# Sixteen routed experts: by groups of four with 128 slots, or ranked one by one with 128 or 64 slots

### What is the reference?

```python
scores = jax.nn.sigmoid((xt @ router_w).astype(jnp.float32))
biased = (scores + router_b.astype(jnp.float32)).reshape(T, N_GROUPS, EXPERTS_PER_GROUP)
group_score = lax.top_k(biased, MOE_TOP_K)[0].sum(-1)
best_group = jnp.argmax(group_score, axis=-1).astype(jnp.int32)
in_group = jnp.take_along_axis(biased, best_group[:, None, None], axis=1)[:, 0]
local = lax.top_k(in_group, MOE_TOP_K)[1]
expert_idx = best_group[:, None] * EXPERTS_PER_GROUP + local
gate = jnp.take_along_axis(scores, expert_idx, axis=1)
gate = gate / gate.sum(-1, keepdims=True)
...
def expert_block(args):
    xi, e = args
    return (jax.nn.silu(xi @ w_gate[e]) * (xi @ w_up[e])) @ w_down[e]
```

### Which lines change?

The experts are ranked on the chip by their counts of tokens. Expert 0 has rank 0 and is loaded without routing; the others are ordered by count, and 15 numbers are read into registers of the DMA queue as their loads come up. Ranks 0 to 3 run on all 256 tokens (two units each), ranks 4 to 7 on their own tokens in 128 slots, ranks 8 to 15 in 64 slots each. These last eight run as four pairs: two experts share the 128 partitions of a PSUM bank, one on each half, and multiply the float32 weights as they land, with no split into float16 parts. The order of ranks is `ORDER`. Tokens are gathered by float16 matmuls with a high and a low part of the activations. The loads after rank 0 may also use two slots more in the arena; slots and buffers of high parts are handed out by the time at which they come free. In each layer expert 0's loads are the only ones issued ahead of the routing.

```diff
-PAIR_GROUP = "0TXYAYZZ"
-PAIR_HALF = (0, 1, 1, 0, 0, 1, 0, 1)
...
+ORDER = ((0,), (1,), (2,), (8, 9), (10, 11), (4,), (12, 13), (5,), (14, 15), (6,), (7,), (3,))
+UNITS = [(ranks, t) for ranks in ORDER for t in (range(T) if ranks[0] < 4 else (None,))]
+NU = len(UNITS)
+FEW = [i for i in range(NU) if UNITS[i][1] is None]
+SPLIT_EARLY = {2: 1, 3: 1, 7: 1, 12: 1, 14: 1}
+SPLIT_LATE = {2: 1, 4: 1, 7: 1, 9: 3, 11: 3, 12: 1, 13: 3, 14: 1}
+ROUTE_PE = {"logits": 1, "counts": 2}
+ROUTE_ACT = {"scores": 1, "rows": 2}
+ROUTE_DVE = {"best": 1, "ids": 2, "pairs": 3, "rows": 4, "slots": 5, "gates": 6}
+FILL_GATES, FILL_PAIRS, FILL_SINGLES = 16, 17, 18
+FILLS_UP = {3: (4,), 4: (6,), 5: (16,), 6: (10,), 7: (13,), 10: (18,)}
+FILLS_TURN = {2: (2,), 3: (5,), 4: (7,), 5: (8,), 6: (11,), 7: (14,)}
+FILLS_DOWN = {2: (3,), 5: (9,), 6: (12,), 7: (15, 17)}
+
...
+    if _h < 2 * MOE0:
+        _s, _b = _h % RING, _h % HIS
+    else:
+        _s = min(range(RING + 2 if _late else RING), key=lambda s: (_slot[s], s))
+        _b = min(range(8 if _late else 6 if _key else 4), key=lambda b: (_hi[b], b))
...
+        SLOT_MORE = (arena[:, 9216:11264], arena[:, 20480:22528])
...
+                gate_up(0, 0)
+                gate_up(0, 1)
+                down(0)
+                if gains is not None:
+                    gb(gains)
+                sp.wait_ge(sig("route_dve"), DVE_STEPS * layer + ROUTE_DVE["ids"])
+                for i in range(2, NU + 2):
+                    if i < NU and first_unit(i):
+                        for b in range(2):
+                            for r in UNITS[i][0]:
+                                gate_up(r, b)
+                    if i >= 4 and first_unit(i - 2):
+                        for r in UNITS[i - 2][0]:
+                            down(r)
...
+                def up(i):
+                    ranks, t = UNITS[i]
+                    bank = 4 + i % 2
+                    if i >= 2:
+                        hidden_ready(i - 2)
+                    if is_pair(i):
+                        if i == FEW[0]:
+                            filled(7)
+                        c = 128 * (block_of(i) - 4)
+                        for b in range(2):
+                            w = [loaded(2 * n0 + EXPERT_AT["up", r, b]) for r in ranks]
+                            for k in range(4):
+                                kk = 4 * b + k
+                                for j in range(2):
+                                    ins = pe.matmul(ps[64 * j:64 * j + 64, bank, :], xg_f[:, kk, c + 64 * j:c + 64 * j + 64],
+                                                    w[j][:, k, :], start=(kk == 0), stop=(kk == KD - 1), skip_group_check=True)
+                                    if k == 3:
+                                        ins.then_inc(sig("w_used"), 1)
+                        return
+                    if t is None:
+                        if i == FIRST_SINGLE:
+                            filled(15)
+                        u, c = (xg_hi, xg_lo), slice(P * block_of(i), P * block_of(i) + P)
+                    else:
+                        u, c = (aT_hi, aT_lo), slice(P * t, P * t + P)
+                    for b in range(2):
+                        h = 2 * n0 + EXPERT_AT["up", ranks[0], b]
+                        w_h, w_l = operands(h) if t == 1 else weights(h)
                         for k in range(4):
-                            ins = products(4 + 2 * b + t, aT_hi, aT_lo, 4 * i + k, slice(t * P, (t + 1) * P), w_h, w_l, k)
-                        if t == T - 1:
+                            kk = 4 * b + k
+                            for m, (x, w) in enumerate(((u[0], w_h), (u[0], w_l), (u[1], w_h))):
+                                ins = pe.matmul(ps[:, bank, :], x[:, kk, c], w[:, k, :], start=(kk + m == 0),
...
+                    if is_pair(i):
+                        w = [loaded(2 * n0 + EXPERT_AT["down", r]) for r in ranks]
+                        if few_before(i):
+                            pe.wait_ge(sig("moe_y_lo"), len(FEW) * layer + few_before(i))
+                        for f in range(2):
+                            for h in range(2):
+                                for j in range(2):
+                                    ins = pe.matmul(ps[64 * j:64 * j + 64, 6 + h, :],
+                                                    hT_f[:, i % 2, f * P + 64 * j:f * P + 64 * j + 64],
+                                                    w[j][:, f, h * 512:(h + 1) * 512], start=(f == 0), stop=(f == 1),
+                                                    skip_group_check=True)
...
+                def gather(f):
+
+                    if f >= 2:
+                        filled(f - 2 if f != 8 else 16)
+                    pe.wait_ge(sig("route_dve"), DVE_STEPS * layer + ROUTE_DVE["pairs" if f < 8 else "slots"])
+                    pe.wait_ge(sig("route_dve"), DVE_STEPS * layer + ROUTE_DVE["rows"])
+                    k, c = slice(P * (f % 8), P * (f % 8) + P), slice(512, D) if f < 8 else slice(0, 512)
+                    for x in (x_hi, x_lo):
+                        for t in range(T):
+                            ins = pe.matmul(ps[:, 6 + f % 2, :], x[:, t, k], slot_of[:, t, c], start=(x is x_hi and t == 0),
+                                            stop=(x is x_lo and t == T - 1))
...
+                up(0)
                 pe.wait_ge(sig("ld_router"), 16)
                 router(0)
+                turn_tile(turn, 1)
                 pe.wait_ge(sig("xp_act"), 4 * turn + 4)
                 pe.wait_ge(sig("xp_dve"), 4 * turn + 4)
-                gate_up(0, 1, 0, False, (0,))
-                router(1).then_inc(sig("logits"), 1)
-                gate_up(0, 1, 0, False, (1,))
-                for b in range(3):
-                    empty(b)
-                pe.wait_ge(sig("router_exp"), layer + 1)
+                router(1).then_inc(sig("route_pe"), 1)
                 pe.wait_ge(sig("aT_lo"), 4 * layer + 2)
-                for j in range(NE // 2):
-                    pair(j)
+                up(1)
+                counts()
+                turn_h(0)
+                turn_h(1)
+                pe.wait_ge(sig("route_act"), ACT_STEPS * layer + ROUTE_ACT["scores"])
+                down(0)
+                down(1)
+                fills((0, 1))
+                for i in range(2, NU):
+                    up(i)
+                    fills(FILLS_UP.get(i, ()))
+                    if i > 2:
+                        turn_h(i - 1)
+                    fills(FILLS_TURN.get(i, ()))
+                    if i - 3 in FEW:
+                        tokens(i - 3)
+                    if i >= 4:
+                        down(i - 2)
+                    fills(FILLS_DOWN.get(i, ()))
+                turn_h(NU - 1)
+                down(NU - 2)
+                pe.wait_ge(sig("moe_y_lo"), len(FEW) * (layer + 1))
+                token_tile(NU - 3, 0, True)
+                token_tile(NU - 3, 1)
+                last_down(NU - 1)
...
+                weigh(0)
+                weigh(1)
+                expert_ids()
+                h_low(0)
+                h_low(1)
+                slot_rows()
+                one_hots(512, 64, 4, 8)
+                dve.wait_ge(sig("route_act"), ACT_STEPS * layer + ROUTE_ACT["rows"])
+                dve.scalar_tensor_tensor(out=x_lo, in0=x_tok[:, :, :], scalar=A_POW, in1=x_hi, op0=ALU.mult, op1=ALU.subtract)\
+                    .then_inc(sig("route_dve"), 1)
+                rank_gates()
+                one_hots(0, 128, 0, 4)
+                few_gates()
+                fills((0, 1))
+                splits(2)
+                for i in range(2, NU):
+                    splits(SPLIT_EARLY.get(i, 0))
+                    if i == 6:
+                        dve.drain()
+                    weigh(i)
+                    fills(FILLS_UP.get(i, ()))
+                    if i > 2:
+                        h_low(i - 1)
+                    fills(FILLS_TURN.get(i, ()))
+                    splits(SPLIT_LATE.get(i, 0))
+                    fills(FILLS_DOWN.get(i, ()))
+                    if i - 2 in FEW:
+                        y_low(i - 2)
+                h_low(NU - 1)
...
```

More of the change, by code:

```diff
@@ new lines, with raw, is_pair, block_of @@
+PE_STEPS, ACT_STEPS, DVE_STEPS = FILL_PE[-1], FILL_ACT[-1], FILL_DVE[-1]
+def raw(r):
+    return r >= 8
+def is_pair(i):
+    return len(UNITS[i][0]) == 2
+def block_of(i):
+    r = UNITS[i][0][0]
+    return r // 2 if raw(r) else r - 4
+def few_before(i):
+    return sum(j < i for j in FEW)
+def first_unit(i):
+    return UNITS[i][1] != 1
+def singles_before(i):
+    return sum(not is_pair(j) for j in range(i))
+def up_halves(i):
+    return [("up", r, b) for b in range(2) for r in UNITS[i][0]]
@@ L109, with down_halves @@
+def down_halves(i):
+    return [("down", r) for r in UNITS[i][0]]
+FIRST_SINGLE = next(i for i in FEW if not is_pair(i))
+EXPERT_HALVES = up_halves(0) + down_halves(0)
+for _i in range(2, NU + 2):
```

(108 more changed lines are left out.)

765 lines of the change are left out of this document (293 added, 472 removed).

### What does the profiler show before the change?

One profiled execution on the slowest core, in us unless ns is written; L12 is line 12 of the kernel. 1 busy time (PEld: TensorE's weight loads), 2 busy tenths in 40 slices (PEclk: granted clock), 3 DMA queues, 4 the chain that ended last, 5 costly groups with the idle time before them and its releaser, 6 DMA issues.

```text
span 1335.7 us, 18276 instructions
## 1 busy us (share of the span) xinstructions
PE 1292.7 (97%) x7410; PEld 723.6 (54%) x7418; DVE 940.6 (70%) x1138; ACT 711.2 (53%) x759; POOL 93.5 (7%) x57
## 2 busy tenths in 40 slices
PE   8999999999999989999999999999989989999996
PEld 4686655456654445556567556444445545644443
DVE  6686776978764586555578576777876776778586
ACT  5466655346544364344456346565734673756462
POOL 1000000000000013000034003000004000300000
PEclk9999999999999999999999999999999999999999
DMA  9474434655655655565630235787936503569692
GB/s 319 147 253 158 158 108 155 224 200 194 232 189 197 234 201 189 189 220 199 210 127 1 84 129 185 258 294 250 364 140 215 195 1 127 190 217 318 223 341 97
DMA packets 152815, 258.14 MB, mean 193 GB/s; under 512 B 8913, under 2 KB 81692, under 8 KB 152732
## 3 DMA queue, kind: packets, MB, share of 16 engines
q1 hardware_dynamic: 152732, 256.97, 56.3%
HBM read 255.88 MB, written 1.07 MB: 192 GB/s over the span
## 4 chain that ended last, share of the span: by engine, by line
PE 85%; DVE 8%; ACT 3%; issue 2%; DMA 1%; DVEq 1%; POOL 1%; POOLq 0%; SPq 0%; ACTq 0%
PE ps L1266 14%; PE ps L1041 12%; PE ps L754 9%; PE ps L735 7%; PE ps L1085 6%; PE ps L1043 6%; PE ps L1359 5%; DVE w_ring L2012 4%; PE ps L1001 3%; PE ps L772 3%; PE ps L1322 3%; PE ps L1390 2%; PE ps L1228 2%; PE ps L1182 1%; ACT w_hi L1560 1%
## 5 line engine op out<-in xcount | busy, mean ns | idle before, releaser
L2012 DVE SCALAR_TENSOR_TENSOR w_ring<-w_ring,w_hi 128x2048 f16<-128x2048 f32 (+2 forms) x206 | 465.1, 2269 | 142.2 <-ACT w_hi L1560 141.1
L1560 ACT ACTIVATE w_hi<-w_ring 128x2048 f16<-128x2048 f32 (+2 forms) x206 | 381.8, 1865 | 218.8 <-PE ps L1085 50.9
L1041 PE MATMUL ps<-actT,w_hi 128*128 128x512 f16 x608 | 197.8, 379 | 0.0
L1043 PE MATMUL ps<-actT,w_ring 128*128 128x256 f16 x608 | 165.7, 273 | 0.0
L1266 PE MATMUL ps<-w_hi,arena 128*128 128x512 f16 x432 | 134.3, 379 | 0.0
L1266 PE MATMUL ps<-w_ring,arena 128*128 128x512 f16 x352 | 133.4, 379 | 0.0
L1560 ACT ACTIVATE arena<-ps 128x256 f16<-128x256 f32 (+7 forms) x85 | 59.4, 709 | 139.0 <-PE ps L1043 70.3
L754 PE MATMUL ps<-w_hi,actT 128*128 128x512 f16 x384 | 116.7, 379 | 3.0 <-DVE w_ring L2012 2.9
L735 PE MATMUL ps<-w_hi,actT 128*128 128x512 f16 (+2 forms) x384 | 111.8, 367 | 2.0 <-DVE actT L2017 2.0
L1041 PEld LDWEIGHTS ps<-actT,w_hi 128*128 128x128 f16 x608 | 59.5, 98 | 71.5
L1266 PE MATMUL ps<-arena 128*128 128x512 f16 x272 | 84.2, 379 | 0.0
(11 more groups left out here) (443 smaller groups left out, 2021.6 us busy)
## 6 DMA issues: line engine op xcount, KB each, us to landing
w_ring<-in_dil_w_in SPq DMA_DIRECT2D x36, 1024.0 KB, 5.0
w_ring<-in_w_ff SPq DMA_DIRECT2D x32, 1024.0 KB, 5.1
w_ring<-in_exp_w_gate SPq DMA_DIRECT2D x64, 512.0 KB, 4.3
w_ring<-in_exp_w_up SPq DMA_DIRECT2D x64, 512.0 KB, 5.3
w_ring<-in_exp_w_down SPq DMA_DIRECT2D x32, 1024.0 KB, 5.5
w_ring<-in_w_in SPq DMA_DIRECT2D x24, 1024.0 KB, 4.8
w_ring<-in_sb_w_in SPq DMA_DIRECT2D x12, 1024.0 KB, 5.3
w_ring<-in_w_branch SPq DMA_DIRECT2D x8, 1024.0 KB, 5.0
```

The lines of the kernel that those rows point to most:

```text
L1041: pe.matmul(ps[:, bank + c, :], w_h[:, k, cols], aT[:, kk, :], start=(kk == 0), stop=False, skip_group_check=True)
L1043: ins = pe.matmul(ps[:, bank + c, 0:S], w_l[:, k, cols], aT[:, kk, 0:S], start=False, stop=(kk == KD - 1), skip_group_check=True)
L1560: return act.activation(dst, src, ACT.Copy, scale=scale)
L2012: dve.scalar_tensor_tensor(out=lo16(h)[:, 0:kn * c], in0=w_ring[:, h % RING, 0:kn * c], scalar=W_POW, in1=hi16(h)[:, 0:kn * c], op0=ALU.mu ...
```

### What were the times without the change?

| what | before |
|---|---|
| time, median of 3 runs | 1337.77 us (1336.95 to 1339.46) |
| span of the profiled execution | 1335.7 us |
| TensorE (PE) busy | 1292.7 us, 97% of the span |
| VectorE (DVE) busy | 940.6 us, 70% |
| ScalarE (ACT) busy | 711.2 us, 53% |
| read from HBM | 255.88 MB, 192 GB/s over the span |
| rest of a split, L2012 on VectorE | 206 of 2269 ns |
| high part of a split, L1560 on ScalarE | 206 of 1865 ns |
| expert loads, issue to landing | 4.3 us (gate), 5.3 us (up), 5.5 us (down) |

### What happened to the run time?

Change in run time: -1.4%.

The changed kernel takes 1319.38 us (median of 4 runs, 1317.5 to 1321.65), the kernel before 1337.53 us in the same comparison. The ratio is 0.9862 (95% interval 0.9844 to 0.9881): about 18 us faster. The profiled executions span 1335.7 and 1315.7 us, so the traces have 20.0 us to explain.

What follows compares the result with a forecast made beforehand. TensorE was taken to bound both expert stages: 206.3 us each before, against 176 to 184 of work, 8 of gap and 2 of waits. About 15 us saved a stage, 30 in all, gave 1307 us, range 1284 to 1330.

Steps and rivals of the forecast that it cites:

- a couple: In the float32 pairs, two 512-column matmuls, one per expert, run at the same time: 0.89 to 1.07 us, pairs 43 to 51 us.
- The work of a stage: TensorE's work in each expert stage, without waits: 176 to 184 us, 22 to 30 us less than before.
- The gap behind the routing: After routing, TensorE runs dry: ids, 5.8 us landing, two splits of about 2 us, against about 10 us work; 8 us a stage.
- The loads: After the gap, 45 halves land in 131 us at 361 GB/s, less than TensorE's work; slots cost 2 us of waits a stage.
- The way to a slower kernel: Expert-stage loads stay at 246 GB/s: 222 us a stage, kernel about 1369 us; chance of slower 0.12.

### Why was the prediction right in direction and 12 us too low?

The forecast was 1307 us, 30 us less, and faster with chance 0.85. The kernel is faster, by 18 us; the time lies inside the range given.

**What made it faster.** The eight experts with fewest tokens run as four float32 pairs, both experts of a pair on TensorE at the same time, and four experts instead of six run on all tokens. A pair's gate and up product takes 7.02 us. With all matmuls of one expert issued ahead of the other's it took 12.22 us and the kernel 1368.3 us, 49 us more and 31 us above the kernel before. The overlap of the two 64-wide matmuls is therefore what the gain hangs on, and its main cause. The forecast had priced a couple, that is one matmul of 512 columns from each expert of a pair, at 0.89 to 1.07 us, from narrower matmuls elsewhere in the kernel; it is 0.88 us.

The shares can be estimated from the traces. A unit of float16 products takes 5.18 us for gate and up and 2.60 for down, 7.8 us; a pair takes 7.02 and 3.58, 10.6 us. Four pairs in place of eight units save about 20 us a stage; without the overlap (12.22 and 5.35 us) they would cost 8 us. The two experts that no longer run on all tokens save two units, about 16 us a stage. No run took the ranking away alone, so this second share is reckoned and not shown.

**The work of a stage: right to within a few microseconds.** The forecast was 176 to 184 us without waits. The first stage takes 200.6 us, of which 18.9 are the gap around the routing and about 5 are later waits: some 176 us. The second, reckoned in the same way, is near 171 us, 5 us under the range.

**The gap behind the routing: the term that was mis-sized.** The forecast was 8 us a stage: the ids of the next experts, the landing of their weights, two splits, against the work at hand. The gap cost 18.9 and 17.9 us, 21 us more in the two stages together. The waits that hang on the ids and the weights are near the forecast, 7.7 and 7.0 us, in part by chance, since the second and third points below are in them. The rest is half clock, 7.8 and 8.7 us, and the waits ahead of the ids, 3.4 and 2.2 us, which the forecast did not have. Three things were left out:

- The clock and the order ahead of the ids. The forecast took TensorE's waits at their own length. In the new order the second part of the router stands directly behind the turn of the second tile and waits 1.6 us for it; in the kernel before, the first router part and 12 products stood between (4.3 us), and there was no wait. At this wait in the second stage, and 1.4 us behind it in the first, the granted clock fell from 1.00 to 0.50, and after later waits again; it was 0.73 on the average of the 30 us from 785 to 815 us, and the three blocks of 24 matmuls around the gap took 7.0 to 8.3 us instead of 5.18. This is 7.8 and 8.7 us of the 18.9 and 17.9, with the router's second part counted in the second stage. With GpSimd's work on the residual left out, the wait of 1.6 us and the fall of the clock stayed. That the order made this wait is read from the two traces; no run put the 12 products back.
- The order behind the landing. The first split of the next expert's weights stood behind copies of gathered tokens that wait for TensorE. With the splits put ahead of the copies the kernel took 1313.9 us, 5.5 us less.
- VectorE held up by GpSimd. The change also let GpSimd finish the residual at the start of the routing instead of later. Three VectorE steps then took 2.83, 3.10 and 2.32 us instead of 0.81, 1.23 and 0.18. With that work left out the kernel took 1316.3 us, only 3.1 us less, since the ids then stood behind a VectorE step that waits for TensorE's second unit; with the splits ahead as well it took 1308.0 us, 11.4 us less. Moved behind the ids instead, the same work made it 1331.4 us, 12 us more.

The Trainium skill, "SBUF — State Buffer", section Who interferes with whom, says that VectorE and GpSimd share a pair of ports, that VectorE contends for it with an instruction of two SBUF inputs or in a two-port mode, and that in such a mode whoever issues first gets the pair for the whole instruction and the other "fully blocks". The trace agrees: a scaling of 0.81 us that starts 0.07 us behind a GpSimd multiply of 2.35 us takes 2.83 us, and a step on 32 columns beside GpSimd's adds takes 2.32 us instead of 0.18.

**The loads: right in kind.** The forecast took 2 us of waits a stage, because 45 halves need 131 us at 361 GB/s. The core drew 364 to 386 GB/s in the pairs, and the later waits were about 5 us. The way to a slower kernel that the forecast named, loads held to 246 GB/s, did not come.

**What the forecast did not look at.** The end of the first stage: two splits for the next mixer (4.5 us on VectorE, from 967.2 us) now run beside TensorE's last products and ahead of the normalisation, so TensorE stands still 5.9 us before the turn of the tile, where it had not waited before; the clock is then at 0.50 until about 983 us. From the stage's last matmul to the next projection it is 12.4 us, 7.0 more. This is read from the two traces; no run moved those splits. On the other side, the first stage of the kernel before was 213.2 us and not the 206 that the forecast took from the second, so there was more to gain, and the mixer after it became 2.8 us shorter.

**How much was luck.** The sum behind the 30 us, two stages of 206.3 us less 180 of work, 8 of gap and 2 of waits, gives 32.6 before rounding. Against it stand 21 us of gap, 6 of later waits, 7 at the end of the first stage and 0.4 at the start; for it, 12 us less work than the middle of 176 to 184, 7 from the longer first stage of before and 2.8 of the mixer. The misses cancel in good part, and what is left is the 20.0 us of the traces. Without the 22 us for it the kernel would have taken some 1341 us, outside the range.

What stays open is how much of the remaining gap is the routing's own steps and how much the landing: with GpSimd's work left out and the splits put ahead, about 8.4 us of waits were left from 770 to 830 us.

### What carries over to other kernels?

Two small float32 products with separate weights shared TensorE on two halves of the output partitions at the price of one (0.88 us a couple) where the program alternated between them; this paid for leaving out the float16 split where few rows are used. When the address of the next load comes from a computation, count the whole chain up to the first matmul that uses it, in each engine's program order, and price TensorE's work around the gap at half clock (three blocks took 7.0 to 8.3 us instead of 5.18). Before work on GpSimd is moved, look which VectorE steps it will then run beside: here both places tried cost something, and removing one delay showed the next one behind it.

### What did the hardware show that was not expected?

- TensorE overlaps the two halves even when the program does not alternate. Alternating records took 7.02 us a gate and up product, runs of eight records 8.90, one expert wholly before the other 12.22, where 32 records of 0.43 us one after another would be 13.7. Each change of half gave back 1.5 to 1.6 us, (13.7 - 8.9) / 3 and 13.7 - 12.2, somewhat under four records. With runs of eight, the last run's first record starts alongside the fourth last of the run ahead of it (854.34 and 854.33 us).
- TensorE fell to half clock at a wait of 1.6 us. In the second stage the clock was 1.00 up to 1114 us; ahead of the wait TensorE had done 2.6 us of narrow matmuls, the router's 16 columns and a turn of 128 columns. It was 0.95 from 1114 to 1116 us, the stretch with the wait, and 0.50 from there to 1126 us: the second router part took 3.57 us instead of 1.69 and the second unit 8.31 us instead of 5.18.
- GpSimd is held up as well. A multiply that took 2.35 us beside a scaling on VectorE, which then took 2.83 us instead of 0.81, took 4.33 us itself when it started 0.16 us behind a split of 2.28 us on VectorE, which kept its own length.
